# The first modulation of a long kernel, moved from VectorE to TensorE, with its loads in another order

**Profile.** How to read it: one execution, slowest core, us unless ns; L and a number is a source line. 1 busy time by engine, 2 the same in 40 slices (tenths; PEclk the granted TensorE clock), 3 DMA queues, 4 the chain that set the end, 5 groups by cost and what they waited for, 6 DMA issues and landing times.

```text
span 1968.1 us, 25324 instructions
## 1 busy us (share of the span) xinstructions
PE 1914.3 (97%) x8824; PEld 1545.7 (79%) x8824; DVE 1032.6 (52%) x1529; ACT 449.1 (23%) x766; POOL 1193.8 (61%) x915
## 2 busy tenths in 40 slices
PE   5999999999999999999999999999999999999998
PEld 4787868888888887666788888887786788888886
DVE  7566266665654544456766564324788452323222
ACT  3302341211120022253221111003228321111000
POOL 3743326788876965423688877765552456666773
PEclk7999999999999999999999999999999999999999
DMA  7532223455554532111355553331220122232232
GB/s 307 180 118 75 97 96 108 170 186 198 192 192 172 180 104 86 64 44 43 134 208 190 194 192 132 108 123 65 80 70 23 40 79 97 98 98 98 99 107 75
DMA packets 67376, 242.24 MB, mean 123 GB/s; under 512 B 7498, under 2 KB 7882, under 8 KB 67314
## 3 DMA queue, kind: packets, MB, share of 16 engines
q1 hardware_dynamic: 65536, 237.01, 34.4%
q10 hardware_dynamic: 1778, 4.37, 0.6%
HBM read 239.25 MB, written 2.10 MB: 123 GB/s over the span
## 4 chain that ended last, share of the span: by engine, by line
PE 90%; DVE 4%; ACT 2%; issue 2%; DMA 2%; POOL 1%; SPq 0%; ACTq 0%; DVEq 0%; POOLq 0%
PE gemm L467 24%; PE gemm L468 24%; PE gemm L469 24%; PE gemm L494 2%; PE gemm L496 2%; PE gemm L495 2%; DMA w_raw<-wstream 2%; PE mix L670 1%; PE gemm L823 1%; PE mix L467 1%; DVE sq_acc L1386 1%; PE mix L468 1%; PE mix L469 1%; PE gemm L837 1%; PE gemm L1067 1%
## 5 line engine op out<-in xcount | busy, mean ns | idle before, releaser
L432 POOL TENSOR_TENSOR w_lo<-w_raw,w_hi 128x1024 fp32r<-128x1024 f32 x302 | 734.8, 2433 | 25.2
L467 PE MATMUL gemm<-h_hi,w_hi 128*128 128x512 f32 x1616 | 633.9, 392 | 21.6 <-DVE h_lo L1207 15.0
L469 PE MATMUL gemm<-h_hi,w_lo 128*128 128x512 f32 x1616 | 630.0, 390 | 0.0
L468 PE MATMUL gemm<-h_lo,w_hi 128*128 128x512 f32 x1616 | 630.0, 390 | 0.0
L429 POOL TENSOR_TENSOR pool_gate<-pool_gate 128x1 f32<-128x1 f32 x298 | 117.1, 393 | 648.9 <-PE gemm L469 507.4
L467 PEld LDWEIGHTS gemm<-h_hi,w_hi 128*128 128x128 f32 x1616 | 304.0, 188 | 90.4 <-issue 22.5
L469 PEld LDWEIGHTS gemm<-h_hi,w_lo 128*128 128x128 f32 x1616 | 304.1, 188 | 63.8
L430 POOL TENSOR_SCALAR w_hi<-w_raw 128x1024 fp32r<-128x1024 f32 x302 | 343.6, 1138 | 17.0 <-DMA w_raw<-wstream 17.0
L468 PEld LDWEIGHTS gemm<-h_lo,w_hi 128*128 128x128 f32 x1616 | 304.2, 188 | 62.0
L1101 DVE CUSTOM_DVE_ANT_0 ada_raw<-ada_raw,c_act 128x1024 f32<-128x1024 f32 x128 | 215.7, 1701 | 111.1 <-DMA ada_raw<-adastream 111.1
L469 PE MATMUL gemm<-p_hi,w_lo 128*128 128x512 f32 x528 | 205.4, 389 | 0.0
(11 more groups left out here) (339 smaller groups left out, 1963.5 us busy)
## 6 DMA issues: line engine op xcount, KB each, us to landing
w_raw<-wstream SPq DMA_DIRECT2D x302, 512.0 KB, 3.5
ada_raw<-adastream SPq DMA_DIRECT2D x128, 512.0 KB, 4.3
a_early<-adastream SPq DMA_DIRECT2D x8, 1024.0 KB, 11.7
out<-x_res SPq DMA_DIRECT2D x8, 256.0 KB, 2.2
x_res<-x_in SPq DMA_DIRECT2D x2, 512.0 KB, 6.2
c_act<-c_in ACTq DMA_DIRECT2D x2, 512.0 KB, 6.9
x_res<-x_in ACTq DMA_DIRECT2D x2, 512.0 KB, 8.8
b_dist<-const_in ACTq DMA_DIRECT2D x1, 512.0 KB
```

The costliest lines, as they stand in the source:

```text
L432: pool.tensor_tensor(wlo[s][:], raw[:, u % RAW, :], whi[s][:].bitcast(F32), ALU.subtract).then_inc(w_split, 1)
L467: pe.matmul(out_ap, w_h, r_h, start=first, stop=False)
L468: pe.matmul(out_ap, w_h, r_l, start=False, stop=False)
L469: return pe.matmul(out_ap, w_l, r_h, start=False, stop=last)
```

**Starting point.**

| what | value |
| --- | --- |
| median of 3 runs | 1973.51 us (1971.31 to 1973.82) |
| time of the profiled execution | 1969.87 us |
| its span in the trace | 1968.1 us |
| TensorE (PE) busy | 1914.3 us, 97% of the span |
| VectorE (DVE) busy | 1032.6 us, 52% |
| ScalarE (ACT) busy | 449.1 us, 23% |
| GpSimd (POOL) busy | 1193.8 us, 61% |
| granted TensorE clock, 0 to 10, 10 to 20, 20 to 30, 30 to 40, 40 to 50 us | 1.00, 0.71, 0.67, 0.50, 0.93 |
| PE busy in the same five stretches of 10 us | 8.42, 4.99, 1.99, 4.62, 9.62 us |
| DMA in them | 295, 406, 410, 392, 24 GB/s |

**Reference program.**

```python
cs = jax.nn.silu(c)                                   # c: 1024 values
mod = jnp.matmul(cs, ada_w[layer]) + ada_b[layer]     # 6144 values, float32
sh_m, sc_m, g_m, sh_f, sc_f, g_f = [m[:, None, :] for m in jnp.split(mod, 6, axis=-1)]
h = modulate(x, norm_mix_g[layer], sh_m, sc_m)        # rmsnorm(x) * (1 + sc_m) + sh_m
...
p = jnp.matmul(h, w_in)                               # 1024 x 3584, the first projection
```

**Patch.** The 16 product sums leave VectorE. TensorE multiplies silu(c) as eight single columns with the modulation's weights, eight matmuls of 256 columns for each slice in two rounds over four groups of 32 array columns (`mod_rows`); each group leaves one row of 256 partial sums in PSUM. ScalarE copies the bank to SBUF, and two more matmuls against a column of ones add the four rows and turn them into columns (`mod_cols`). The array `adastream` is laid out for that on the host (an exchange of axes). VectorE adds bias and gain to 128x1 columns and scales each slice once; ScalarE makes the high part. The first two chunks are multiplied slice by slice together (before: four), with the products of the low part one slice behind; chunks 2 to 7 follow one after another. The loads of the repeated `c`, of most constants and of the masks are issued from ScalarE's queue at slice 4 (before: at the start, and behind the squares), and both first weight chunks and five modulation pieces stand ahead in SyncE's queue.

```diff
-WARM = (2, 4, 4, 14)
+WARM = (2, 4, 4, 10)
...
+        ccol = acol[:, 64:64 + KT]
+        MOD_ROWS = (M[1], G[3])
+        MOD_COLS = (G[2], M[2])
...
-            early(sp, 0)
             for n in range(RAW):
                 weights(n, n, False)
-            early(sp, 1)
-            early(sp, 2)
+            for k in range(5):
+                early(sp, k)
             for n in range(RAW, 2 * RAW):
                 weights(n, n % RAW, True)
-                early(sp, n + 1)
             for k in range(5, KT):
...
+            def keep_warm_ones(n):
+                for _ in range(n):
+                    pe.matmul(M[0][:, 0:256], sqacc[:, 0:P], sqacc[:, 0:256], start=True, stop=True)
+            def mod_rows(k):
+                pe.wait_ge(ada_first[k], 16)
+                if k == 0:
+                    pe.wait_ge(cact_ready, 1)
+                if k >= 2:
+                    pe.wait_ge(sig("mod_rows_copied"), k - 1)
+                for s in range(2):
+                    for j in range(4):
+                        d = 2 * j + s
+                        mm = pe.matmul(MOD_ROWS[k % 2][32 * j:32 * j + 1, 0:2 * P], ccol[:, d:d + 1],
+                                       ada_early[:, 2 * k + d // 4, 2 * P * (d % 4):2 * P * (d % 4) + 2 * P],
+                                       start=(s == 0), stop=(s == 1), tile_position=(0, 32 * j), skip_group_check=True)
+                        if s == 1:
+                            mm.then_inc(sig("mod_rows"), 1)
+            def mod_cols(k):
+                pe.wait_ge(sig("mod_rows_copied"), k + 1)
+                if k >= 2:
+                    pe.wait_ge(sig("first_gain"), k - 1)
+                for v in range(2):
+                    mm = pe.matmul(MOD_COLS[k % 2][:, v:v + 1], sqt[:, k % 2, v * P:(v + 1) * P], sqacc[:, 0:1], start=True, stop=True,
+                                   skip_group_check=True)
+                mm.then_inc(sig("mod_cols"), 1)
+            def opening_tiles():
+                def high(k):
+                    pe.wait_ge(hhi_ready, k + 1)
+                    for u in range(2):
+                        pe.matmul(G[u][:], whi[u][:, k * P:(k + 1) * P], Hhi[:, k, :], start=(k == 0), stop=False)
+                        pe.matmul(G[u][:], wlo[u][:, k * P:(k + 1) * P], Hhi[:, k, :], start=False, stop=False)
+                def low(k):
+                    pe.wait_ge(h_ready, k + 1)
+                    for u in range(2):
+                        mm = pe.matmul(G[u][:], whi[u][:, k * P:(k + 1) * P], Hlo[:, k, :], start=False, stop=(k == KT - 1))
+                        if k == KT - 1:
+                            mm.then_inc(pe_done, 1)
+                mod_rows(0)
+                mod_cols(0)
+                for k in range(KT):
+                    if k + 1 < KT:
+                        mod_rows(k + 1)
+                    if k == 0:
+                        for u in range(2):
+                            pe.wait_ge(gfree[u], G0["even_in"][u])
+                        pe.wait_ge(w_split, 2)
+                    high(k)
+                    if k + 1 < KT:
+                        mod_cols(k + 1)
+                    if k:
+                        low(k - 1)
+                low(KT - 1)
...
+            keep_warm_ones(2)
             pe.wait_ge(const_in_sem, 16)
             bc[0] += 1
             bcast(rstdps, bc[0])
-            keep_warm(WARM[2])
+            keep_warm_ones(4)
...
-            tiles("even_in", 2, wide=4)
+            opening_tiles()
+            for u in range(2, 4):
+                tile_chunk(u, u, u, G0["even_in"][u])
+            for u in range(4):
+                tile_chunk(4 + u, u, u, G0["even_in"][u] + 1)
+            pe.wait_ge(const_in_sem, 32)
...
             def first_modulation(k):
 
-                dve.wait_ge(ada_first[k], 16)
-                for u, m in ((0, k), (1, KT + k)):
-                    product_sum(ada_early[:, 2 * k + u, :], C1, col("ada_b", m), modv[:, m:m + 1])
-                dve.wait_ge(ada_used, 2 * k + 2)
-                dve.scalar_tensor_tensor(out=acol[:, k:k + 1], in0=modv[:, KT + k:KT + k + 1], scalar=1.0,
+                dve.wait_ge(sig("mod_cols"), k + 1)
+                sums = MOD_COLS[k % 2]
+                dve.tensor_tensor(modv[:, k:k + 1], sums[:, 0:1], col("ada_b", k), ALU.add).then_inc(ada_used, 2)
+                dve.scalar_tensor_tensor(out=acol[:, k:k + 1], in0=sums[:, 1:2], scalar=modv[:, KT + k:KT + k + 1],
                                          in1=col("norm_mix_g", k), op0=ALU.add, op1=ALU.mult).then_inc(sig("first_gain"), 1)
 
+            def first_scaled(k):
+                dve.wait_ge(sig("first_gain"), k + 1)
+                if k >= 4:
+                    dve.wait_ge(h_ready, k - 3)
+                dve.scalar_tensor_tensor(out=work[:, k % 4, :], in0=X[:, k, :], scalar=acol[:, k:k + 1], in1=rstdps[:],
+                                         op0=ALU.mult, op1=ALU.mult).then_inc(t_ready, 1)
             def first_low(k):
 
                 dve.wait_ge(hhi_ready, k + 1)
-                dve.tensor_tensor(Hlo[:, k, :], work[:, k % 4, :], Hhi[:, k, :].bitcast(F32), ALU.subtract).then_inc(h_ready, 1)
-            def first_scaled(k):
-                dve.tensor_tensor(XN[:, k, :], X[:, k, :], rstdps[:], ALU.mult).then_inc(sig("first_scaled"), 1)
-            for m in range(1, KT):
-                dve.wait_ge(sq_ready, m + 1)
-                if m > 1:
-                    dve.wait_ge(sq_added, m - 1)
+                dve.scalar_tensor_tensor(out=Hlo[:, k, :], in0=work[:, k % 4, :], scalar=modv[:, k:k + 1], in1=Hhi[:, k, :].bitcast(F32),
+                                         op0=ALU.add, op1=ALU.subtract).then_inc(h_ready, 1)
+            for i, m in enumerate((1, 4, 5, 2, 3, 6, 7)):
+                dve.wait_ge(sq_ready, i + 2)
+                if i:
+                    dve.wait_ge(sq_added, i)
                 dve.tensor_tensor(XN[:, 0, :], XN[:, 0, :], XN[:, m, :], ALU.add).then_inc(sq_added, 1)
-            dve.wait_ge(cact_ready, 1)
             dve.wait_ge(cols_loaded, 16)
-            first_modulation(0)
+            link(dve.tensor_scalar(modv[:, KT:2 * KT], col("ada_b", KT, KT), 1.0, None, ALU.add))
             rms_n[0] += 1
             ready(inverse_rms(4, rms_n[0]))
-            first_modulation(1)
+            first_modulation(0)
             spread()
             first_scaled(0)
-            first_scaled(1)
-            for k in range(KT):
-                if k + 2 < KT:
-                    first_modulation(k + 2)
-                    first_scaled(k + 2)
-                first_low(k)
+            for k in range(1, KT):
+                first_modulation(k)
+                first_scaled(k)
+                first_low(k - 1)
+            first_low(KT - 1)
...
-            act.dma_start(cact[:, 0, :], c_in[:, 0, :]).then_inc(c_loaded[0], 16)
+            act.dma_start(ccol, ccol_in).then_inc(c_loaded[0], 16)
             for m in range(2, 4):
                 act.dma_start(X[:, 2 * m:2 * m + 2, :], x_in[:, 2 * m:2 * m + 2, :]).then_inc(x_loaded[m], 16)
             act.dma_start(cols[:], cols_in).then_inc(cols_loaded, 16)
-            act.dma_start(cst[:], const_in[:, 0:CST["dist"]]).then_inc(const_in_sem, 16)
+            act.dma_start(cst[:, 0:CST["ones"]], const_in[:, 0:CST["ones"]]).then_inc(const_in_sem, 16)
             act.wait_ge(c_loaded[0], 16)
-            act.activation(cact[:, 0, :], cact[:, 0, :], ACT.Silu).then_inc(cact_ready, 1)
-            for m in range(KT):
+            act.activation(ccol, ccol, ACT.Silu).then_inc(cact_ready, 1)
+            for m in (0, 1, 4, 5, 2, 3, 6, 7):
                 if m % 2 == 0:
                     act.wait_ge(x_loaded[m // 2], 16)
                 act.activation(XN[:, m, :], X[:, m, :], ACT.Square).then_inc(sq_ready, 1)
             act.preload_act_table(ACT.Sqrt)
-            act.dma_start(masks[:].rearrange("p m f -> p (m f)"), mask_in).then_inc(mask_loaded, 16)
-            act.dma_start(cact[:, 1, :], c_in[:, 1, :]).then_inc(c_loaded[1], 16)
             act.wait_ge(cols_loaded, 16)
             nrm[0] += 1
             act.wait_ge(norm_sum, nrm[0])
             act.activation(rms[:, 0:4], normps[:, 0:4], ACT.Sqrt, bias=col("eps"), scale=1.0 / D).then_inc(rms_ready, 1)
+            def copy_rows(k):
+                act.wait_ge(sig("mod_rows"), 4 * k + 4)
+                if k >= 2:
+                    act.wait_ge(sig("mod_cols"), k - 1)
+                act.activation(sqt[:, k % 2, 0:2 * P], MOD_ROWS[k % 2][:, 0:2 * P], ACT.Copy).then_inc(sig("mod_rows_copied"), 1)
+            copy_rows(0)
             for k in range(KT):
-                act.wait_ge(sig("first_gain"), k + 1)
-                act.wait_ge(sig("first_scaled"), k + 1)
-                if k >= 4:
-                    act.wait_ge(h_ready, k - 3)
-                link(act.activation(work[:, k % 4, :], XN[:, k, :], ACT.Identity, scale=acol[:, k:k + 1], bias=modv[:, k:k + 1]))
```

(32 more changed lines are left out.)

**After the run.** Change in run time: +0.35%.

The change made the kernel slower: 1979.76 us (median of 6 runs, 1976.55 to 1982.05) against 1971.88 us before (6 runs, 1971.26 to 1973.82). The ratio is 1.0035, with a 95% interval of 1.0024 to 1.0045. In the profiled execution the span is 1978.3 us.

The account below looks back on a forecast made before the run. TensorE, busy for 97% of the span, was taken as the bound, so only the opening counted: 25 us, seven rings (31.5), tail 2 and chunks 2 and 3 (11) put chunk 4 5 us later, giving 1979 us, between 1969 and 1988.

Parts of the forecast that it names:

- The ring: Opening, each slice: rows, ScalarE's copy and high part, then products and columns; 4.5 us per slice, against 3.8 us before.
- The rows: Ring, TensorE: 16 float32 records at 0.33 us, 1.3 us if all four column groups stream together, 5.2 us one after another.
- good overlap: Ring: the condition under which the forecast put its listed terms at 4.5 us per slice.
- the six products: Ring, TensorE: four high products and two low ones at 0.23 us, 1.4 us.
- the columns: Ring, TensorE: four records at about 0.2 us, 0.8 us.
- the wait for copy and high part: Ring, ScalarE: high part 0.63 us, copy perhaps 0.4 us, handing over 0.2 us, before TensorE goes on.
- The strongest way to the other side: Opening: groups overlap fully at full clock, ring about 3.3 us, chunk 4 near 61 us, 1970 us; faster by over 0.2%: 0.25.
- Two chunks in place of four: Opening: each slice's ring carries two chunks instead of four; chunks 2 and 3 then add 48 products, 11 us.
- The start: Opening: product sums gone, first pieces and x earlier, so chunk 0's first product near 25 us, against 35.38 us before.
- The sum: Opening: 25 us, seven rings 31.5 us, tail 2 us, chunks 2 and 3 11 us; chunk 4 begins near 69.5 us.
- From there to the end: Full stream from chunk 4 on: a shift of chunk 4's start should reach the end nearly whole.
- freed VectorE time: Later stages: it buys little, because they wait for TensorE; no size given.

**Why the prediction was right, and which of its terms were off.**

The forecast was 1979 us, slower, because chunk 4 would begin about 5 us later; 1979.76 us was measured, and chunk 4 began 8.5 us later (72.92 against 64.41 us). The direction and one of its two mechanisms hold, but the time is nearer than the terms were. Two words for what follows: chunk 4 is the first one of the full stream behind the opening, and the ring is the path of one slice in the opening, in which TensorE multiplies the modulation's rows, ScalarE copies them and makes the slice's high part, and TensorE goes on with products, columns and the next rows.

**The main cause.** Two separate losses make the kernel slower, and each was taken away by itself. The first is the new order of loads: it lands the first two weight chunks early, GpSimd splits them while VectorE adds the squares of the first norm, and six adds take 7.91 us (9.86 to 9.95 us in the three other profiled executions in which the two meet), in place of 4.67 us where no split runs beside them. The first high product then comes 4.5 us later in the mean. With the old order of loads put back alone the kernel took 1973.83 us, 5.9 us less; with GpSimd's first split held back until the adds were done it took 1974.43 us. The second is the ring of each slice, in which ScalarE copied the next slice's rows before it made this slice's high part and TensorE waited for it: with these two steps exchanged alone it took 1975.48 us, 4.3 us less with the same work on every engine. With the split held back and the steps exchanged it took 1970.18 us, against 1972.46 us for the kernel before.

**The ring: right.** It was put at 4.5 us a slice and measured 4.27 us at full clock, with ScalarE's copy and high part on it as forecast. The terms listed for it add up to 4.7 us, from which "good overlap" took 0.2 us without a row for it. Single terms were off both ways: the six products took 1.67 us where 1.4 us was put, the columns 0.36 us where 0.8 us was put, and the wait for copy and high part 1.19 us where 1.2 us was put. The rows cost 1.04 us from first to last record where 1.3 us was put, so the four column groups do run side by side. The strongest way to the other side, full overlap of the groups and a ring of 3.3 us, had its condition met but not its result: the rows were as short as could be hoped, and the ring stayed long because of the wait for ScalarE. It took the exchange on ScalarE to bring it to 3.51 us.

**Two chunks in place of four: half right.** The forecast counted it as a loss that each slice carries only two chunks. Multiplying chunks 2 and 3 in the opening too changed nothing for the better when their products stood behind the low ones (1981.94 us), and gained 5.5 us when they filled TensorE's wait (1974.26 us). In these runs the width matters only for what it could put into the wait.

**The start: mis-sized, and the step that failed.** It is "The change takes the product sums away and brings the first pieces and x earlier; I estimate that the first product of chunk 0 starts near 25 us". It started at 28.36 us. VectorE's adds ended at 17.0 us, later than the 13.86 us before, since the forecast moved the loads without asking what the earlier weights would set off on GpSimd. The first piece of the modulation did not come earlier in the queue either: both weight chunks now stand ahead of it. Where splits and adds were kept apart the first product came at 25.20 and 25.13 us, so the 25 us would have held. Where they met it came between 28.36 and 31.08 us in four profiled executions. In that of the changed kernel TensorE also had a mean clock of 0.67 in the first ring, which took 5.24 us in place of 3.66 us at 1.00; in two of the other three late starts it took 3.66 us too, so that part is not a sure one, and what lowered the clock stays open.

**The sum.** Seven rings with the slow first one took 30.1 us (28.36 to 58.48) where 31.5 us was put, and the last of them, which has no rows to make, 3.53 us. The tail took 2.95 us where 2 us was put, at a mean clock of 0.63 (1.94 us at 1.00 with the split held back), and chunks 2 and 3 took 11.49 us where 11 us was put. So chunk 4 came 3.4 us later than the 69.5 us of the sum. That the forecast time still came out within 1 us is partly luck: its 5.5 us were added to 1973.51 us, the median of three runs; over six runs the kernel before stands at 1971.88 us, and the medians are 7.9 us apart.

**From there to the end: right, with one reason hardly tested.** The forecast let a shift of chunk 4 reach the end nearly whole. What follows the start of chunk 4 took 1905.4 us, 1903.7 us before, and 1902.9 to 1905.6 us in the profiled executions of all eight kernels. The forecast also said that freed VectorE time would buy little there. Of the 18.4 us of work that VectorE lost, only 4.1 us lie behind the start of chunk 4, so the runs say little on it. The other 14.3 us lie in the opening, where TensorE had waited for VectorE, and there the freed time did help: the first high product came at 28.36 us in place of 35.38 us. But from there to chunk 4 it then took 44.6 us in place of 29.0 us.

**What to carry to other kernels.**

Price a move to another engine as a ring: follow one slice through every engine, and count what each engine does in its own order before the step that the next one waits for; a copy for the next slice ahead of a result for this one cost 4.3 us here. When loads change places, ask which idle engine they wake and what it will run beside: an earlier landing that nobody needed cost 5.9 us. And on an engine that is the bottleneck, put added work into its waits: the same products cost 7.7 us less inside TensorE's wait than beside it.

**What the runs showed of the hardware.**

VectorE's adds of two SBUF tiles of 128x512 take 0.70 us alone (the first below began before the split did), and 1.35, 2.65 and 1.35 us beside GpSimd's split (pieces of the chain in the changed kernel):

```profile
10.69 0.70 DVE x_over_rms L1294
...
11.48 1.35 DVE x_over_rms L1294
...
12.92 2.65 DVE x_over_rms L1294
...
15.67 1.35 DVE x_over_rms L1294
```

GpSimd's two steps grew as well, from 1.04 and 2.34 us in the run with the split held back to 1.48 and 2.65 us, though not each time: with the two steps on ScalarE exchanged, the first of them took 1.05 us beside the adds. Even a VectorE instruction over 128x8 elements, 0.17 us alone, took 2.31 us there, and ended with the split's step:

```profile
16.55 2.66 POOL L433 TENSOR_TENSOR w_lo<-w_raw,w_hi 128x1024 fp32r<-128x1024 f32 x1
16.93 2.31 DVE L1296 TENSOR_SCALAR modv<-cols 128x8 f32<-128x8 f32 x1
```

The Trainium skill, page "SBUF — State Buffer", section "Who interferes with whom", says that a VectorE instruction with two SBUF inputs contends with a GpSimd instruction that reads SBUF. The adds agree with that (0.70 us against 1.35 to 2.65 us). Of VectorE's two-port modes the same section of the Trainium skill says that whoever issues first holds the shared ports for its whole instruction while the other is blocked. That fits the instruction of 2.31 us, but in which mode it ran is not shown here. That GpSimd's steps grew too, by 0.3 to 0.4 us where they did, suggests that in a stream of instructions both sides pay.

Four matmuls of a single weight column in four column groups overlap almost fully, in float32 too: 16 records of 128x256 with a mean of 378 ns each lie within 1.04 us. Eight records of float32 matmuls of 256 columns over the full array, 379 ns each, took 1.89 us just before, at the same granted clock of 1.00, which would be 3.8 us for 16:

```profile
22.05 1.89 PE L600 MATMUL mix<-sq_acc 128*128 128x256 f32 x8
```

The Trainium skill, page "TensorEngine Tiling (Array Packing)", section "Tiling Modes", says that tiles can load weights and multiply in parallel; this trace agrees (1.04 us against 3.8 us).
